# Stage 3 of a two-layer kernel: units of one key block by four heads and 256 queries, with operations on 1024 columns

**Trace summary.** How to read it: one execution, slowest core, us unless ns; L and a number is a source line. 1 busy time by engine, 2 the same in 40 slices (tenths; PEclk the granted TensorE clock), 3 DMA queues, 4 the chain that set the end, 5 groups by cost and what they waited for, 6 DMA issues and landing times. The chain is left out here.

```text
span 2233.3 us, 48522 instructions
## 1 busy us (share of the span) xinstructions
PE 2078.4 (93%) x19816; PEld 1447.7 (65%) x19816; DVE 1480.4 (66%) x2616; ACT 1176.8 (53%) x2561; POOL 622.2 (28%) x590
## 2 busy tenths in 40 slices
PE   4889999999999999499999999999997899999997
PEld 4536666666666666289889998889996344444342
DVE  7655555555555554247766777776776888888886
ACT  3734444444434444234544554544554888878885
POOL 3700001000000000145343334343333344444442
PEclk9989999999999999799999999999999899999999
DMA  8652222222222231810000110010103922110110
GB/s 312 189 165 87 86 78 93 78 78 83 78 91 88 85 97 40 257 36 28 28 32 28 38 40 28 28 31 28 39 30 83 272 67 66 40 57 39 39 38 29
DMA packets 139806, 174.57 MB, mean 78 GB/s; under 512 B 48576, under 2 KB 99904, under 8 KB 139584
## 3 DMA queue, kind: packets, MB, share of 16 engines
q1 hardware_dynamic: 139296, 170.41, 24.1%
q10 hardware_dynamic: 288, 1.05, 0.1%
HBM read 122.39 MB, written 49.03 MB: 77 GB/s over the span
## 5 line engine op out<-in xcount | busy, mean ns | idle before, releaser
L343 POOL TENSOR_TENSOR g_stage<-g_stage,g_nh_row 128x1024 f32<-128x1024 f32 x16 | 52.3, 3271 | 752.5 <-DVE g_stage L731 752.5
L2101 POOL TENSOR_TENSOR s_hi<-s_sp,b_cols 128x512 bf16<-128x512 f32 x144 | 163.0, 1132 | 285.2 <-DVE s_sp L2210 283.9
L1663 PE MATMUL m_bank<-h_hi,w_all 128*128 128x128 bf16 (+1 forms) x1280 | 218.5, 220 | 23.3 <-POOL m_arena L1240 19.7
L1663 PE MATMUL m_bank<-m_h_hi,w_all 128*128 128x128 bf16 (+1 forms) x1280 | 217.1, 219 | 4.0 <-DVE m_arena L1576 2.1
L1664 PE MATMUL m_bank<-h_lo,w_all 128*128 128x128 bf16 (+1 forms) x1280 | 218.2, 220 | 0.0
L1665 PE MATMUL m_bank<-h_hi,w_all 128*128 128x128 bf16 (+1 forms) x1280 | 218.1, 220 | 0.0
L1665 PE MATMUL m_bank<-m_h_hi,w_all 128*128 128x128 bf16 (+1 forms) x1280 | 216.8, 219 | 0.0
L1664 PE MATMUL m_bank<-m_h_lo,w_all 128*128 128x128 bf16 (+1 forms) x1280 | 216.8, 219 | 0.0
L824 PE MATMUL g_bank<-w_all,h_hi 128*128 128x512 bf16 x512 | 197.5, 386 | 13.9 <-ACT g_stage L462 7.7
L825 PE MATMUL g_bank<-w_all,h_hi 128*128 128x512 bf16 x512 | 197.1, 385 | 0.0
L826 PE MATMUL g_bank<-w_all,h_lo 128*128 128x512 bf16 x512 | 196.6, 384 | 0.0
(11 more groups left out here) (394 smaller groups left out, 6026.1 us busy)
## 6 DMA issues: line engine op xcount, KB each, us to landing
g_piece<-in_w_dram SPq DMA_DIRECT2D x64, 268.0 KB, 3.3
g_piece<-in_w_mod_t_dram SPq DMA_DIRECT2D x48, 256.0 KB, 3.1
w_hi<-g_piece_hi SPq DMA_DIRECT2D x64, 134.0 KB, 1.9
w_lo<-g_piece_lo SPq DMA_DIRECT2D x64, 134.0 KB, 2.1
g_xs<-in_x_dram SPq DMA_DIRECT2D x16, 512.0 KB, 3.9
g_stage<-in_ada_w_dram SPq DMA_DIRECT2D x16, 512.0 KB, 8.3
s_xr<-x SPq DMA_DIRECT2D x16, 512.0 KB, 4.1
out_dram<-s_xr SPq DMA_DIRECT2D x16, 512.0 KB, 2.6
```

The costliest lines, as they stand in the source:

```text
L343: pool.tensor_tensor(r_sb.rearrange("p (h e) -> p h e", h=GH), r_sb.rearrange("p (h e) -> p h e", h=GH), nh_row[:].unsqueeze(1).broadcast_ ...
L1663: pe.matmul(out, l_hi, r_hi, start=(k == 0), stop=False)
L2101: pool.tensor_tensor(hi[g % NH][:], sp_[k], one_col.broadcast_to([P, 512]), ALU.mult).then_inc(s["hi_done"], 1)
```

**Starting point.**

| what | value |
|---|---|
| median time | 2235.39 us |
| profiled execution: its time | 2235.16 us |
| profiled execution: its span | 2233.3 us |
| first score copy of stage 3 (L2199) | starts at 1729.28 us |
| last gate of stage 3 (L2227) | starts at 2214.98 us |
| busy from 1900 to 2000 us: PE, DVE, ACT, POOL | 94.16, 86.38, 83.23, 41.40 us |
| granted clock from 1900 to 2000 us | 1.00 |
| 1536 columns on DVE (L1510, in stage 2) | 1.76 us |

**Task.**

```python
def block(args):                      # one block of 128 queries
    qb, n = args
    z = jnp.einsum('bhqd,bhsd->bhqs', qb, kh) * (S_DH ** -0.5)
    strict = kpos[None, :] < tpos[:, None]
    log_keep = jnp.where(strict, jax.nn.log_sigmoid(-z), 0.0)
    suffix = lax.cumsum(log_keep, axis=-1, reverse=True) - log_keep
    a = jnp.where(strict, jnp.exp(jax.nn.log_sigmoid(z) + suffix), 0.0)
    return jnp.einsum('bhqs,bhsd->bhqd', a, vh)
...
y_s = stickbreak_branch(sq, sk, sv) * jax.nn.silu(sz)
y = jnp.concatenate([y_m, y_a, y_s], axis=-1) @ w_out
return x + gate[:, None] * rmsnorm_2(y, g_post)
```

**Patch.** A unit is now one key block by all four heads by 256 queries, and the operations on ScalarE, VectorE and GpSimd have 1024 columns, apart from those that read one bank of scores. The first key block of a pass is done for its later 128 queries only (512 columns). There are 72 units instead of 144, one accumulator of 1024 columns instead of two of 512, and two or three buffers of each kind instead of four or six. Steps are as many as units plus three, and up to five output blocks lie in one. The order within VectorE's step is another, as is TensorE's (values before sums). The norm of the output works on both halves of a row at once, and the last pass forms its output in fewer operations. The diff is cut to its core; waits and helpers that only follow the new numbering are left out.

```diff
+        ab = [sb(f"ab{n}", [P, W4]) for n in range(2)]
+        sp_ = [sb(f"sp{n}", [P, W4]) for n in range(2)]
+        NH = 3
+        zs = [sb(f"zs{n}", [P, W4]) for n in range(NH)]
+        ar = [sb(f"ar{n}", [P, W4]) for n in range(2)]
+        hi = [sb(f"hi{n}", [P, W4], BF16) for n in range(NH)]
+        lo = [sb(f"lo{n}", [P, W4], BF16) for n in range(NH)]
...
-        banks = [ctx.enter_context(nc.psum_tensor(f"s_bank{b}", [P, 512], F32)) for b in range(8)]
         NZ = 3
-        Z, C, O, M = banks[0:3], banks[3:5], banks[5], banks[6:8]
+        Z = [ctx.enter_context(nc.psum_tensor(f"s_z{b}", [P, 512], F32)) for b in range(NZ)]
+        O = ctx.enter_context(nc.psum_tensor("s_o", [P, 512], F32))
+        M = [ctx.enter_context(nc.psum_tensor(f"s_m{b}", [P, 512], F32)) for b in range(2)]
+        C = ctx.enter_context(nc.psum_tensor("s_c", [P, W4], F32))
...
-        COUNT = [UNITS * (n + 1) for n in range(NP2)]
-        BASE = [sum(COUNT[:n]) for n in range(NP2 + 1)]
-        NU = BASE[NP2]
+        SUP = [(n, u) for n in range(NP2) for u in range(2 * n + 2)]
+        FIRST = [SUP.index((n, 0)) for n in range(NP2)] + [len(SUP)]
+        FILL = [sum(1 if u == 0 else 2 for _, u in SUP[:g]) for g in range(len(SUP) + 1)]
+        NU = len(SUP)
...
         LAST = NP2 - 1
-        SOFT, LOW, SUMS, WEIGHT, VALUES = 1, 2, 4, 4, 6
+        SOFT, LOW, SUMS, WEIGHT, VALUES = 1, 1, 2, 2, 3
         STEPS = NU + VALUES
...
-        def unit(g):
-            n = next(m for m in range(NP2) if g < BASE[m + 1])
-            u = g - BASE[n]
-            return n, u, u % UNITS, u < UNITS, n - u // UNITS
+        def width(g):
+            return W4 // 2 if SUP[g][1] == 0 else W4
+
+        def fills(g):
+            return range(FILL[g], FILL[g + 1])
...
+        START, ROWS = 4, 8
...
-            while at < len(blocks) and at < room + 8 and n_here < 2:
+            while at < len(blocks) and at < room + 8 and n_here < 5:
                 n, k, b = blocks[at]
-                if b >= EARLY and n < LAST and step < gate_step(n) + 3:
+                if b >= EARLY and n < LAST and step < gate_step(n) + 2:
                     break
-                if n_here == 1 and at >= room:
+                if n_here >= 3 and at >= room:
...
+            def high(g):
+                w = width(g)
+                pool.wait_ge(s["sp_done"], g + 1)
+                wait("cs_done", g - NH + 2)
+                pool.tensor_tensor(hi[g % NH][:, 0:w], sp_[g % 2][:, 0:w], one_col.broadcast_to([P, w]), ALU.mult)\
+                    .then_inc(s["hi_done"], 1)
...
-                    act.activation(ab[k], zs[g % NH][:], ACT.Abs).then_inc(s["abs_done"], 1)
+                w = width(g)
+                wait("sp_done", g - 1)
+                if SUP[g][1] < 2:
+                    act.wait_ge(s["z_read"], FILL[g + 1])
+                    act.activation(ab[g % 2][:, 0:w], zs[g % NH][:, 0:w], ACT.Abs).then_inc(s["abs_done"], len(fills(g)))
                 else:
-                    act.wait_ge(s["z_done"], g + 1)
-                    act.activation(ab[k], Z[g % NZ][:], ACT.Abs).then_inc(s["abs_done"], 1)
-                act.wait_ge(s["abs_done"], g + 1)
-                act.activation(ab[k], ab[k], ACT.Exp, scale=-1.0).then_inc(s["abs_exp"], 1)
+                    for j, f in enumerate(fills(g)):
+                        act.wait_ge(s["z_done"], f + 1)
+                        act.activation(ab[g % 2][:, j * 512:(j + 1) * 512], Z[f % NZ][:], ACT.Abs).then_inc(s["abs_done"], 1)
+                act.wait_ge(s["abs_done"], FILL[g + 1])
+                act.activation(ab[g % 2][:, 0:w], ab[g % 2][:, 0:w], ACT.Exp, scale=-1.0).then_inc(s["abs_exp"], 1)
                 act.wait_ge(s["abs_exp"], g + 1)
-                act.activation(ab[k], ab[k], ACT.Ln, bias=one_col).then_inc(s["ln_done"], 1)
+                act.activation(ab[g % 2][:, 0:w], ab[g % 2][:, 0:w], ACT.Ln, bias=one_col).then_inc(s["ln_done"], 1)
...
             def weight(g):
-                k = g % UNITS
+                w = width(g)
                 act.wait_ge(s["arg_done"], g + 1)
-                act.activation(ar[k][:], ar[k][:], ACT.Exp).then_inc(s["a_done"], 1)
+                act.activation(ar[g % 2][:, 0:w], ar[g % 2][:, 0:w], ACT.Exp).then_inc(s["a_done"], 1)
...
+            def y_square(n, tt):
+                act.wait_ge(s["y_read"], UNITS * n + 2 * tt + 2)
+                wait("y_stat", 2 * (n - 1) + tt + 1)
+                act.activation(y_part[:, 2 * tt:2 * tt + 2, :].rearrange("p a c -> p (a c)"), y_tile(tt), ACT.Square,
+                               accum_out=ssy[:, 2 * tt:2 * tt + 1]).then_inc(s["y_sq"], 1)
+                act.wait_ge(s["y_sq"], 2 * n + tt + 1)
+                act.activation(lny[:, tt:tt + 1], ssy[:, 2 * tt:2 * tt + 1], ACT.Ln, scale=1.0 / D, bias=eps_col)\
+                   .then_inc(s["y_stat_mid"], 1)
+                act.wait_ge(s["y_stat_mid"], 2 * n + tt + 1)
+                wait("y_scaled", 2 * (n - 1) + tt + 1)
+                act.activation(rsy[:, tt:tt + 1], lny[:, tt:tt + 1], ACT.Exp, scale=-0.5).then_inc(s["y_stat"], 1)
...
             def z_copy(g):
...
                 wait("arg_done", g - NH + 1)
-                dve.wait_ge(s["z_done" if diagonal else "abs_done"], g + 1)
-                if diagonal:
-                    ins = dve.tensor_tensor(heads2(zs[g % NH][:]), heads2(Z[g % NZ][:]),
-                                            cap[:, k // 2:k // 2 + 1, :].broadcast_to([P, 2, T2]), ALU.min)
+                for j, f in enumerate(fills(g)):
+                    dve.wait_ge(s["z_done" if u < 2 else "abs_done"], f + 1)
+                    dst = zs[g % NH][:, j * 512:(j + 1) * 512]
+                    if u == 0:
+                        ins = dve.tensor_tensor(by_head(dst, 4), by_head(Z[f % NZ][:], 4),
+                                                cap[:, 0:1, T:T2].broadcast_to([P, 4, T]), ALU.min)
+                    elif u == 1:
+                        ins = dve.tensor_tensor(by_head(dst, 2), by_head(Z[f % NZ][:], 2),
+                                                cap[:, 1:2, :].broadcast_to([P, 2, T2]), ALU.min)
+                    else:
+                        ins = dve.tensor_copy(dst, Z[f % NZ][:])
+                    ins.then_inc(s["z_read"], 1)
+
+            def softplus(g):
+                w = width(g)
+                dve.wait_ge(s["ln_done"], g + 1)
+                dve.wait_ge(s["z_read"], FILL[g + 1])
+                wait("lo_done", g - 1)
+                dve.scalar_tensor_tensor(sp_[g % 2][:, 0:w], zs[g % NH][:, 0:w], 0.0, ab[g % 2][:, 0:w], ALU.max, ALU.add)\
+                   .then_inc(s["sp_done"], 1)
+
+            def low(g):
+                w = width(g)
+                dve.wait_ge(s["hi_done"], g + 1)
+                dve.tensor_tensor(lo[g % NH][:, 0:w], sp_[g % 2][:, 0:w], hi[g % NH][:, 0:w], ALU.subtract)\
+                   .then_inc(s["lo_done"], 1)
+
+            def exponent(g):
+                w = width(g)
+                dve.wait_ge(s["cs_done"], g + 1)
+                wait("av_done", g - 1)
+                if SUP[g][1] == 0:
+                    ins = dve.tensor_tensor(by_head(ar[g % 2][:, 0:w], 4), by_head(zs[g % NH][:, 0:w], 4),
+                                            by_head(C[:], 4)[:, :, T:T2], ALU.subtract)
                 else:
-                    ins = dve.tensor_copy(zs[g % NH][:], Z[g % NZ][:])
-                ins.then_inc(s["z_read"], 1)
-
-            def softplus(g):
-                k = g % UNITS
-                dve.wait_ge(s["ln_done"], g + 1)
-                dve.wait_ge(s["z_read"], g + 1)
-                wait("lo_done", g - 3)
-                dve.scalar_tensor_tensor(sp_[k], zs[g % NH][:], 0.0, ab[k], ALU.max, ALU.add).then_inc(s["sp_done"], 1)
-
-            def low(g):
-                dve.wait_ge(s["hi_done"], g + 1)
-                dve.tensor_tensor(lo[g % NH][:], sp_[g % UNITS], hi[g % NH][:], ALU.subtract).then_inc(s["lo_done"], 1)
-
-            def exponent(g):
-                k = g % UNITS
-                dve.wait_ge(s["cs_done"], g + 1)
-                wait("av_done", g - 3)
-                dve.tensor_tensor(ar[k][:], zs[g % NH][:], C[k % 2][:], ALU.subtract).then_inc(s["arg_done"], 1)
+                    ins = dve.tensor_tensor(ar[g % 2][:], zs[g % NH][:], C[:], ALU.subtract)
+                ins.then_inc(s["arg_done"], 1)
...
+            def last_gain(k):
+                half = slice(k % 2 * 512, (k % 2 + 1) * 512)
+                dve.wait_ge(s["y_read"], UNITS * LAST + k + 1)
+                dve.tensor_tensor(y_part[:, k, :], y_sb[:, k, :], gp_row[:, half], ALU.mult).then_inc(s["y_gain"], 1)
+
+            def last_y(k):
+                tt, half = k // 2, slice(k % 2 * 512, (k % 2 + 1) * 512)
+                dve.wait_ge(s["y_stat"], 2 * LAST + tt + 1)
+                dve.wait_ge(s["y_gain"], k + 1)
+                dve.wait_ge(x_in[LAST % 2], 32 * (LAST // 2 + 1))
```

(199 more changed lines are left out.)

30 lines of the change are left out of this document (10 added, 20 removed).

**Forecast.** The prediction took a VectorE-GpSimd loop and TensorE, in turns, to bound stage 3, and TensorE afterwards. 2235 us less 28 (stage 3 from 486 to 458) less 2 (the end) gave 2205 us, range 2187 to 2222 us.

**After the run.** Run time went down by 2.5%.

The changed kernel takes 2177.9 us (median of 4 runs, 2175.28 to 2183.14), the kernel before 2235.42 us in the same runs: a ratio of 0.9746, with a 95% interval from 0.9727 to 0.9764. The forecast was 2205 us, the range 2187 to 2222 us. The direction was right, and the gain of 57.5 us is nearly twice the 30 us forecast.

What follows compares the result with a forecast made beforehand.

Steps and rivals of the forecast that it cites:

- What bounds the kernel before: Stage 3: a VectorE-GpSimd loop of 3.04 us per softplus and TensorE's own work, about 445 us, take turns as limit.
- TensorE becomes the limit: Stage 3 after the change: TensorE sets the pace at about 6.2 us per full step, VectorE needing about 5 us.
- TensorE's work after, 433 us: Stage 3: halving the first key block saves 12 us of sums, scores and values in all, so 433 us remain.
- the 445 us from which the forecast started: TensorE's own work in stage 3 before the change: 144 x 1.97 + 248 x 0.65, about 445 us.
- The allowance for filling, draining and gates, 25 us: Stage 3: coarser steps fill and drain more slowly and pass ends wait for the gate, adding 25 us.
- the 458 us forecast for it: Stage 3 as a whole after the change: 458 us in place of 486.
- Wide operations pay their fixed cost once: VectorE in stage 3: one operation on 1024 columns pays a fixed cost once and takes an estimated 1.15 us.
- The end: The fused last operations after stage 3 give back about 2 us.
- The rival, one chain through the single accumulator: Stage 3: one accumulator chains the operations; a full step takes 7.5 us, kernel near 2270 us; chance of slower 0.05.

**Why the prediction was wrong in size.**

The change made the kernel 57.5 us faster (2177.9 us against 2235.42 us); 30 us were forecast, and the measured time lies outside the range of 2187 to 2222 us. The main cause is that, in stage 3, TensorE became the limit and had less work of its own than was forecast: stage 3 fell from 485.7 to 427.0 us. The gain has three parts, each put back or taken alone:

- VectorE no longer waits for GpSimd's high part in most units (58.1 us in 114 of 144 before, 23.2 us in 17 of 72 after). In the kernel before, moving nothing but the score copy ahead of the low part brought stage 3 from 485.7 to 460.9 us: 24.8 us.
- The first key block is done for half the queries. With it done whole again in the changed kernel stage 3 took 443.3 us: 16.3 us.
- The values of four heads stand together. With them in two groups again in 56 steps it took 441.1 us: 14.1 us.

Together that is 55.2 of 58.7 us; by the medians of the whole time the three are 24.0, 14.6 and 10.4 us, 49 of 57.5 us. As the first was taken from the kernel before and the others were put back into the changed kernel, their sum alone proves little. TensorE's own work, reckoned below from the spacing of its matmuls, gives the same split: it fell from about 440 to about 407 us, and what stage 3 takes beyond it fell from 46 to 20 us. With the one moved copy the kernel before was already down to 21 us.

Point by point:

**What bounds the kernel before: right.** The prediction named a loop through VectorE and GpSimd of 3.04 us a unit beside TensorE's own 445 us. Its own work was nearer 440 us, and the one moved copy shows the loop's share, 24.8 us.

**TensorE becomes the limit: right.** The chain of work from 1990 to 2030 us consists of TensorE's matmuls to more than 98%, where before its shares by line name GpSimd's high part (17.2%), VectorE and ScalarE, and no matmul among the larger ones. Work given back to TensorE was paid for in full: with the first key block whole again, about 14 us of matmuls, stage 3 took 16.3 us more, and with the values in two groups, about 15 us, 14.1 us more.

**TensorE's work after, 433 us: the step that failed.** The forecast took a full step at about 6.2 us, by keeping the old price of every matmul and taking off only the halved key block, 12 us. By the spacing of the rows TensorE's own work was about 440 us before: 1.99 us for each of 144 units, less 7 us for the sums that the first two units of each pass do without, and 160 us of output blocks. It is about 407 us after. 16 us went with the first key block, 2.0 us a pass and not 1.5: two units of 1.99 us without their carried sums, 3.1 us, became one of 1.5 us, and the carried sums behind it fell by 0.4 us. 17 us went with the full steps, 64 of 0.27 us, and this term was missing. A group of float32 values costs 0.23 us besides 0.22 us for each head, and joining two groups takes one such cost away in each step. The forecast read 0.65 us busy for two heads from a row, and a busy time does not tell what of it is paid once for a group. So of the 26 us between 433 and 407, 17 are the joined groups, 4 the first key block, and 5 lay in the 445 us from which the forecast started, which left out that the first units have no carried sums.

**The allowance for filling, draining and gates, 25 us: near.** Stage 3 lies 20 us above TensorE's own work (427 - 407). With the 26 us above, these 5 us make up the 31 us by which stage 3 fell below the 458 us forecast for it.

**Wide operations pay their fixed cost once: right, but a second effect was not seen.** The 1.15 us forecast for 1024 columns on VectorE came out at 1.14 us from start to start (2072.50 to 2073.64 us in the timeline after). With six of the seven kinds of wide operation in the changed kernel split in two, stage 3 took 11.9 us more, and with all seven 36.1 us. These are no further parts to be added to the three above: they are what the kernel loses where slower engines hold up TensorE. With the softplus alone split it took 17.7 us more, and that is hardly a fixed cost: GpSimd's addition of the output enters between the two halves, and the pair takes 3.45 us where 1.28 us is usual. The Trainium skill, "SBUF — State Buffer", section "Who interferes with whom", has the rule for this: a VectorE operation with two SBUF inputs and a GpSimd operation that reads SBUF exclude each other, and the one that was issued first holds the port to its end. The trace agrees on both sides: behind the addition the pair ends 0.54 us after it, and behind the whole softplus the addition takes 3.22 us instead of 2.35 us. In the kernel before, the same collision struck the low part, for example here (timeline before):

```profile
1886.08 1.27 POOL L2093 TENSOR_TENSOR s_xr<-s_xr,s_y_sb 128x512 f32<-128x512 f32 x1
1886.15 1.75 DVE L2214 TENSOR_TENSOR s_lo<-s_sp,s_hi 128x512 bf16<-128x512 f32 x1 [0.33 <-POOL s_hi L2101]
```

It averaged 0.889 us where 0.69 us is usual, 29 us over 144 units. After the change the low part of 1024 columns averages 1.22 us, its usual time. The moved copy shows how little of the gain is owed to that. With it the low part of the kernel before averaged 0.843 us, so 22 of the 29 us were still there, and yet the 24.8 us were gained. Here are the rows without it and with it (busy us, mean ns, idle us before):

```profile
L2214 DVE TENSOR_TENSOR s_lo<-s_sp,s_hi 128x512 bf16<-128x512 f32 x144 | 128.0, 889 | 58.4 <-POOL s_hi L2101 58.1
L2214 DVE TENSOR_TENSOR s_lo<-s_sp,s_hi 128x512 bf16<-128x512 f32 x144 | 121.4, 843 | 1.5 <-POOL s_hi L2101 1.5
```

At most the other 7 us of collisions can lie in the 24.8 us; what taking the collisions away does by itself was not run.

**The end: right.** The last operations fell from 18.3 to 16.0 us, 2.3 us where 2 us were forecast.

**The rival, one chain through the single accumulator: did not come.** Full steps take 5.66 us with three output blocks, set by TensorE, where that chain would have made 7.5 us by the forecast.

Open is what the order of VectorE's step and what the order of TensorE's step (values first, carried sums ahead of the wait) each contribute in the changed kernel; nor were up to five output blocks in a step, the fewer buffers or the joined norm run by themselves. The one move in the kernel before shows only that an order alone can remove the wait.

**What to carry to other kernels.**

Price a group of matmuls from start to start, with what stands before and behind it, at two group sizes; a busy time hides what a change of kind costs each time. In an in-order loop, put as many operations between a producer on another engine and its consumer as its time needs; one swap of two lines was worth 24.8 us here. Before splitting or moving a VectorE operation with two SBUF inputs, look at which GpSimd operation becomes ready in the gap.

**What was not expected of the hardware.**

- A group of float32 matmuls with weights of 64 columns between bfloat16 ones of 128 costs 0.23 us beside its matmuls (0.675 us for two heads, 1.12 us for four), and doing it twice a step costs that again (5.92 against 5.66 us).
- Which engine waits in a collision of VectorE and GpSimd depends on which began first, and the loser pays most of the other's operation: 2.2 us for a pair of softplus, 0.87 us for an addition.
- A wait can cost twice. With all wide operations split, TensorE's granted clock averaged 0.66 from 1890 to 1895 us, between its two levels of 1.2 and 2.4 GHz, after 5 us in which it was busy for 3.03 us; in the changed kernel it stayed at 1.00 from 1790 to 2150 us.
